# A 15-block expert layer: rows of all blocks but the last gathered during the last block, the last block's rows placed by 0/1 products

### What does this kernel compute?

```
def moe_ffn(h, router_w, router_b, w_gate, w_up, w_down):
    t = h.reshape(B * S, D)
    logits = (t @ router_w) + router_b
    top_v, top_i = lax.top_k(logits, TOP_K)
    top_p = jax.nn.softmax(top_v, axis=-1)
    combine = jnp.sum(jax.nn.one_hot(top_i, N_EXPERTS) * top_p[..., None], axis=1)
    for e in range(N_EXPERTS):
        out = out + combine[:, e:e + 1] * swiglu(t, w_gate[e], w_up[e], w_down[e])
...
x = x + gt2[:, None, :] * moe_ffn(h, ...)
return rmsnorm(x, final_norm_g)
```

### Which lines change?

Four things are done differently.

The share of the softmax is applied to expert rows in slot order, not to gathered rows in token order. After the scatter of tokens GpSimd scatters the eight columns of shares, 128 numbers of 4 bytes each, into a DRAM tensor `share` at `sidx` (slot number turned so that one partition's numbers are adjacent), waits for them after the load of block 1's rows, and loads them as `pslot`, 16 numbers per partition. `xg_first` counts both loads. `results` multiplies by `pslot` and `grow` in one instruction.

The gathers from `ys` begin when the stores of blocks 0 to 13 are done; block 14's rows of `ys` are zeroed at the start of the program. A token's second gather adds to its first in the DMA. The store of block 13 moves from t = 20 to t = 13 of block 14; block 14 has no store.

Block 14's rows reach their tokens by a product with a 0/1 matrix `picked`: VectorE compares the slot numbers with a ramp `iot` (in two goes, in block 14 at j = 1 and j = 6), TensorE turns the result at t = 20, ScalarE copies it. `rows(c)` adds the residual in the same PSUM bank by products with the identity. The gain row `fg` is turned at t = 20 too. `results` for block 14 is cut in two halves.

`combine` is then one addition of the PSUM rows to the gathered rows.

```diff
+sidx = sb("sidx", [2, 4], I32, stack=room)
+pslot = sb("pslot", [16], stack=room)
+iot = sb("iot", [P], stack=room)
...
+share = nc.dram_tensor("share", (16 * P, 1), F32, kind="Internal").ap()
...
+last_hot = xg[:, 1, 0:4 * P].rearrange("p (c s) -> p c s", c=4)
+picked = xg[:, 1, 4 * P:8 * P]
...
+if t == 0:
+    sp.dma_start(share.rearrange("(p n) o -> p (n o)", p=P), ZERO[:, 0:16])\
+        .then_inc(sem("xs_cleared"), 16)
+    sp.dma_start(ys[(NB - 1) * P:NB * P, :], ZERO).then_inc(sem("xs_cleared"), 16)
...
-if b and t == 20:
+if b and t == (20 if b < NB - 1 else 13):
...
-store_slots(NB - 1)
...
-pool.wait_ge(sem("xs_cleared"), 16 * NB)
+pool.wait_ge(sem("xs_cleared"), 16 * (NB + 2))
...
+pool.wait_ge(sem("p_ready"), 1)
+for c in range(4):
+    for k in range(2):
+        pool.indirect_dma_start(share[:], bass.IndirectOffsetOnAxis(ap=sidx[:, k, c:c + 1], axis=0),
+                                rt[:, 64 + 4 * k + c:65 + 4 * k + c], None).then_inc(sem("share_out"), 16)
...
-low_done(pool, NB * NT - 1)
+pool.wait_ge(sem("share_out"), 8 * 16)
+pool.dma_start(pslot[:], share.rearrange("(s b) o -> s (b o)", s=P)).then_inc(sem("xg_first"), 16)
...
-    pool.wait_ge(sem(f"y_out{parity}"), 16 * ((NB + 1 - parity) // 2))
-for c in range(4):
-    for k in range(2):
-        pool.indirect_dma_start(yg[:, c, k, :], None, ys[:],
-                                bass.IndirectOffsetOnAxis(ap=slots[:, k, c:c + 1], axis=0))\
-            .then_inc(sem(f"yg_in{c}"), 16)
+    pool.wait_ge(sem(f"y_out{parity}"), 16 * ((NB - parity) // 2))
+for pair in range(2):
+    for k, c in [(k, 2 * pair + q) for k in range(2) for q in range(2)]:
+        if k:
+            pool.wait_ge(sem(f"yg_in{c}"), 16)
+        pool.indirect_dma_start(htok[:, c, :], None, ys[:],
+                                bass.IndirectOffsetOnAxis(ap=slots[:, k, c:c + 1], axis=0),
+                                compute_op=ALU.add if k else ALU.bypass).then_inc(sem(f"yg_in{c}"), 16)
...
-def residual_in_tokens(c):
-    for k in range(DC):
-        ins = pe.transpose(ps[:, 2 + 2 * (c % 2) + k // 4, (k % 4) * P:(k % 4) * P + P],
-                           x[:, k, c * P:(c + 1) * P], C("ident"))
+def slots_turned():
+    pe.wait_ge(sem("sel_ready"), 5)
+    for c in range(4):
+        ins = pe.transpose(ps[:, 4, c * P:(c + 1) * P], last_hot[:, c, :], C("ident"))
...
-pe.wait_ge(sem("xg_first"), 16)
+pe.wait_ge(sem("xg_first"), 32)
...
+else:
+    feature_row(PR("fg", 0, DC), 0)
+    slots_turned()
...
-residual_in_tokens(0)
-residual_in_tokens(1)
-feature_row(PR("fg", 0, DC), 0)
-for c in (2, 3):
-    pe.wait_ge(sem("htok_ready"), 4 + c)
-    residual_in_tokens(c)
-pe.wait_ge(sem("htok_ready"), 10)
-for c in range(4):
+def rows(c):
+    for half in range(2):
+        if c == 0:
+            pe.wait_ge(sem("y_ready"), NB + half)
+        pe.matmul(ps[:, 2 * c + half, :], picked[:, c * P:(c + 1) * P],
+                  yb[:, 0, half * S:(half + 1) * S], start=True, stop=False)
+        for k in range(4 * half, 4 * half + 4):
+            ins = pe.matmul(ps[:, 2 * c + half, (k % 4) * P:(k % 4) * P + P],
+                            x[:, k, c * P:(c + 1) * P], C("ident"), start=False, stop=(k % 4 == 3))
+    ins.then_inc(sem("htok_done"), 1)
+pe.wait_ge(sem("htok_ready"), 7)
+rows(0)
+rows(1)
+rows(2)
+out_turned(0)
+rows(3)
+for c in range(1, 4):
...
+act.wait_ge(sem("logits_done"), 1)
+act.activation(iot[:], ps[:, 3, P:2 * P], ACT.Copy)
...
-def weighted(c):
-    act.wait_ge(sem(f"yg_in{c}"), 32)
-    act.wait_ge(sem("p_ready"), 1)
-    act.activation(yg[:, c, 0, :], yg[:, c, 0, :], ACT.Copy, scale=rt[:, 64 + c:65 + c])\
-        .then_inc(sem("y_weighted"), 1)
...
-mark(act.activation(sqj, yg[:, c, 0, :], ACT.Square, accum_out=rt[:, 80 + c:81 + c]), "act_step")
+mark(act.activation(sqj, htok[:, c, :], ACT.Square, accum_out=rt[:, 80 + c:81 + c]), "act_step")
...
-act.wait_ge(sem("xs_done"), 8 * 16)
-turned_rows(6, 2, htok[:, 0, :])
-turned_rows(7, 4, htok[:, 1, :])
-turned_rows(8, 0, frow[:, 1, :])
-turned_rows(9, 2, htok[:, 2, :])
-weighted(0)
-turned_rows(10, 4, htok[:, 3, :])
-weighted(1)
+turned_rows(6, 0, frow[:, 1, :])
+act.wait_ge(sem("htok_done"), 7)
+act.activation(picked, ps[:, 4, :], ACT.Copy).then_inc(sem("htok_ready"), 1)
...
-weighted(2)
...
-weighted(3)
...
-dve.wait_ge(sem("xs_cleared"), 16 * NB)
+dve.wait_ge(sem("xs_cleared"), 16 * (NB + 2))
...
-tt(rt[:, 68:72], four(2), rt[:, 64:68]).then_inc(sem("p_ready"), 1)
+link(tt(rt[:, 68:72], four(2), rt[:, 64:68]))
+low7 = pre[:, 0:8].bitcast(I32)
+high = pre[:, 8:16].bitcast(I32)
+flat = slots[:].rearrange("p k c -> p (k c)")
+link(dve.tensor_scalar(low7, flat, P - 1, 4, ALU.bitwise_and, ALU.logical_shift_left))
+link(dve.tensor_scalar(high, flat, 7, None, ALU.logical_shift_right))
+tt(sidx[:].rearrange("p k c -> p (k c)"), low7, high, ALU.bitwise_or).then_inc(sem("p_ready"), 1)
...
-dve.wait_ge(sem("htok_ready"), 5)
+if b == 0:
+    dve.wait_ge(sem("htok_ready"), 5)
+    dve.wait_ge(sem("xg_first"), 32)
...
-    tt(yb[:, b % 2, :], ps[:, 6:8, :].rearrange("p b n -> p (b n)"), grow[:])\
-        .then_inc(sem("y_ready"), 1)
+    stt(yb[:, b % 2, :], ps[:, 6:8, :].rearrange("p b n -> p (b n)"), pslot[:, b:b + 1], grow[:],
+        ALU.mult, ALU.mult).then_inc(sem("y_ready"), 1)
+def last_results(half):
+    dve.wait_ge(sem("tilem_done"), NT * NB - 2 + 2 * half)
+    dve.wait_ge(sem("y_out0"), 16 * (NB // 2))
+    stt(yb[:, 0, half * S:(half + 1) * S], ps[:, 6 + half, :], pslot[:, NB - 1:NB], grow[:, half * S:(half + 1) * S],
+        ALU.mult, ALU.mult).then_inc(sem("y_ready"), 1)
+def first_choice():
+    at = pre[:, 0:8]
+    link(dve.tensor_scalar(at, rt[:, 72:80], -float((NB - 1) * P), None, ALU.add))
+    for c in range(4):
+        ins = dve.tensor_scalar(last_hot[:, c, :], iot[:], pre[:, c:c + 1], None, ALU.is_equal)
+    ins.then_inc(sem("sel_ready"), 1)
+def second_choice():
+    dve.wait_ge(sem("sel_ready"), 4)
+    for c in range(4):
+        ins = stt(last_hot[:, c, :], iot[:], pre[:, 4 + c:5 + c], last_hot[:, c, :], ALU.is_equal, ALU.add)
+    ins.then_inc(sem("sel_ready"), 1)
...
-results(NB - 1)
+        if b == NB - 1 and j == 1:
+            first_choice()
+        if b == NB - 1 and j == 6:
+            second_choice()
+last_results(0)
+last_results(1)
...
-y = yg[:, c, 0, :]
-dve.wait_ge(sem("y_weighted"), c + 1)
-dve.wait_ge(sem("htok_ready"), (6, 7, 9, 10)[c])
-link(stt(y, yg[:, c, 1, :], rt[:, 68 + c:69 + c], y))
-tt(y, y, htok[:, c, :], ALU.add).then_inc(sem("z_ready"), 1)
+dve.wait_ge(sem("htok_done"), 7 + c + 1)
+dve.wait_ge(sem(f"yg_in{c}"), 32)
+tt(htok[:, c, :], ps[:, 2 * c:2 * c + 2, :].rearrange("p b n -> p (b n)"), htok[:, c, :], ALU.add)\
+    .then_inc(sem("z_ready"), 1)
...
-dve.wait_ge(sem("htok_ready"), 8)
+dve.wait_ge(sem("htok_ready"), 6)
...
-stt(yg[:, c, 1, :], yg[:, c, 0, :], rt[:, 88 + c:89 + c], frow[:, 1, :], ALU.mult, ALU.mult)\
+stt(yg[:, c, 1, :], htok[:, c, :], rt[:, 88 + c:89 + c], frow[:, 1, :], ALU.mult, ALU.mult)\
```

### What did one profiled run look like?

How to read it: one execution, slowest core, us unless ns; L and a number is a source line. 1 busy time by engine, 2 the same in 40 slices (tenths; PEclk the granted TensorE clock), 3 DMA queues, 4 the chain that set the end, 5 groups by cost and what they waited for, 6 DMA issues and landing times.

```text
span 1568.9 us, 22626 instructions
## 1 busy us (share of the span) xinstructions
PE 1510.3 (96%) x9030; PEld 1203.1 (77%) x9030; DVE 1161.9 (74%) x1425; ACT 787.1 (50%) x927; POOL 64.1 (4%) x50
## 2 busy tenths in 40 slices
PE   5999999999999999999999999899999999999993
PEld 3667877778888888886688778688888888888883
DVE  4879866676666665446578765689999999999984
ACT  3534246242222222224542364677777777777774
POOL 8200000000000000000000000200000000000001
PEclk9999999999999999999999999999999999999996
DMA  9453211446555554531211005399999999999975
GB/s 356 138 209 108 82 41 60 155 148 199 187 183 183 185 189 150 183 109 54 68 50 50 26 28 187 112 415 410 396 399 397 400 389 395 393 392 403 397 273 174
DMA packets 94599, 340.33 MB, mean 217 GB/s; under 512 B 10016, under 2 KB 14240, under 8 KB 91808
## 3 DMA queue, kind: packets, MB, share of 16 engines
q1 hardware_dynamic: 92048, 329.99, 57.2%
q0 software_dynamic: 2448, 8.91, 1.5%
HBM read 316.85 MB, written 22.02 MB: 216 GB/s over the span
## 4 chain that ended last, share of the span: by engine, by line
PE 88%; DVE 4%; DMA 4%; issue 1%; ACT 1%; POOL 1%; SPq 0%; POOLq 0%; DVEq 0%; ACTq 0%
PE ps L654 34%; PE ps L1250 10%; PE ps L1248 10%; PE ps L1249 10%; PE ps L964 2%; DMA scr<-in_ada 2%; PE ps L992 1%; DVE scr L1748 1%; PE ps L818 1%; PE ps L810 1%; PE ps L976 1%; DMA xs<-sq,slots 1%; PE ps L606 1%; PE ps L1076 1%; PE ps L1077 1%
## 5 line engine op out<-in xcount | busy, mean ns | idle before, releaser
L1745 DVE TENSOR_TENSOR wlm<-rawm,hlo 128x2048 fp32r<-128x2048 f32 x120 | 274.6, 2289 | 16.8 <-ACT hlo L1358 15.6
L1289 ACT ACTIVATE whi<-raw 128x1024 fp32r<-128x1024 f32 (+1 forms) x112 | 123.6, 1103 | 305.0 <-PE ps L654 260.3
L1358 ACT ACTIVATE hlo<-rawm 128x2048 fp32r<-128x2048 f32 x120 | 230.2, 1919 | 72.2 <-PE ps L1250 72.2
L654 PE MATMUL ps<-hhi,whi 128*128 128x512 f32 x624 | 252.2, 404 | 1.3 <-DVE wlo L1755 1.3
L1755 DVE TENSOR_TENSOR wlo<-raw,whi 128x1024 fp32r<-128x1024 f32 (+1 forms) x112 | 144.1, 1287 | 143.2 <-ACT whi L1289 141.0
L654 PE MATMUL ps<-hlo,whi 128*128 128x512 f32 x624 | 243.6, 390 | 0.0
L654 PE MATMUL ps<-hhi,wlo 128*128 128x512 f32 x624 | 243.6, 390 | 0.0
L1249 PE MATMUL ps<-wlm,xgh 128*128 128x512 f32 x480 | 186.8, 389 | 0.0
L1745 DVE TENSOR_TENSOR wlm<-rawm,whm 128x2048 fp32r<-128x2048 f32 x60 | 137.4, 2291 | 25.7 <-ACT whm L1358 25.7
L654 PEld LDWEIGHTS ps<-hhi,whi 128*128 128x128 f32 x624 | 117.3, 188 | 38.1 <-issue 12.6
L1248 PE MATMUL ps<-hlo,xgh 128*128 128x512 f32 x360 | 141.6, 393 | 1.5 <-ACT xgh L1667 1.5
(11 more groups left out here) (327 smaller groups left out, 2534.5 us busy)
## 6 DMA issues: line engine op xcount, KB each, us to landing
rawm<-in_wm SPq DMA_DIRECT2D x360, 512.0 KB, 8.0
raw<-in_w SPq DMA_DIRECT2D x96, 512.0 KB, 3.6
adah<-in_ada SPq DMA_DIRECT2D x56, 512.0 KB, 4.4
scr<-in_ada SPq DMA_DIRECT2D x20, 1024.0 KB, 6.0
raw<-in_w SPq DMA_DIRECT2D x16, 704.0 KB, 4.2
xs<-scr SPq DMA_DIRECT2D x15, 512.0 KB, 5.7
ys<-yb SPq DMA_DIRECT2D x15, 512.0 KB, 8.9
xg<-xs SPq DMA_DIRECT2D x13, 512.0 KB, 7.5
```

The source lines that it names most:

```text
L654: ins = pe.matmul(ps[:, b, :], a, r[:, k0 + k, :], start=(start and first and k == ks[0] and n == 0), stop=(stop and last and k == ks[-1] ...
L1289: act.activation(whi[:, slot, 0:width], raw[:, slot, 0:width], ACT.Copy).then_inc(sem("hi_ready"), 1)
L1358: act.activation(hi_pair(q), raw_pair(q), ACT.Copy).then_inc(sem("him_ready"), 1)
L1745: return dve.tensor_tensor(out, a, b, op)
```

### How long did it take before?

| | us |
|---|---|
| three runs: lowest, median, highest | 1568.59, 1572.52, 1574.78 |
| the profiled execution | 1571.0 |
| its span, from the first to the last instruction | 1568.9 |
| TensorE busy in it | 1510.3 (96%) |
| VectorE busy | 1161.9 (74%) |
| ScalarE busy | 787.1 (50%) |
| GpSimd busy | 64.1 (4%) |

### What was expected?

TensorE, holding 88% of the chain of waits, was taken as the bound. Profiled 1571.0 us +11 (stall) +1.6 (cold clock) +1.3 (twelve transposes) +2.5 (late weights) -10.6 (tail) gave 1577 us, range 1564 to 1589.

### What happened to the run time?

Change in run time: +0.72%.

The changed kernel takes 1585.71 us in the median (seven runs, 1581.37 to 1587.14); the kernel before, timed beside it, 1574.78 (seven runs, 1568.59 to 1578.09). The ratio is 1.0072, with an interval of [1.0055, 1.0088]: slower by 8.7 to 13.9 us. The forecast was 1577, in a range of 1564 to 1589 that holds the result.

What follows compares the result with a forecast made beforehand.

Steps and rivals of the forecast that it cites:

- The share scatters: Start of expert stage, block 0's t = 20: eight hindered share issues delay `xg` and `pslot`, stalling TensorE 11 us (6.5 to 22.5).
- The rule by which I stepped the issues: GpSimd's share issues: each starts 0.30 us after the last, ends 0.84 us after the VectorE subtraction under which it starts.
- Rival 1: Block 0: each small share write takes a queue turn, 0.4 us each; stall 22.5 us, time 1588; chance 0.17.
- Rival 3: Block 0: VectorE does not hinder GpSimd's share issues, eight fit in 10 us; time 1562; chance 0.10.
- The cold clock: After block 0's stall TensorE returns at 1.2 GHz; some 3 us at half speed lose 1.6 us (0 to 3).
- The tail: From last expert product to the end: 25.8 us against 36.4, 10.6 us less (bounds 7 and 12.5).
- rival 4: End of kernel: adding gathers take 16 us or more each, the tail waits for them; time 1583; chance 0.04.
- Rival 5: Block 14: five gather issues before the last subtraction each hold VectorE 0.84 us; time 1580; chance 0.04.
- Weights late in block 14: Block 14: store moved to t = 13 and gathers sharing DMA engines delay the last weight tiles; 2.5 us (0 to 7).
- SP's stop: Block 14: SP waits near 10 us at the moved store, with tiles 13 to 19 behind it; 0.3 us in all.
- Rival 2: Block 14: all eight gathers reach the queue ahead of tile 23, block ends 7 us late; time 1582; chance 0.11.
- VectorE's selection: Block 14: nine operations, up to 2.3 us, hidden under `tokens` and VectorE's waits; 1 us if that cover were gone.

### Why was the prediction right and where it failed?

**The share scatters: right.** Forecast: issues of 2 us and more to 1042.4, `xg` at 1042.7, a stall of 11 us. Measured: to 1042.93, 1042.95, and 9.7 (10.7 by the wait's own row). `pslot` landed at 1053.3 instead of 1054.5. The rule by which I stepped the issues holds for all of them, each held one ending 0.82 to 0.85 us after its subtraction; what I tied it to, two SBUF inputs, was too narrow. That their end came out within half a microsecond is partly luck: one more issue of the token scatter was held (1022.62, 2.82 us), so the first share issue started at 1025.74 and not at 1023.1, and two of the eight, not one, fell into gaps. Rival 1, a queue turn per small write, is out: the last share lands 6.8 us after its issue, with the DMA engines full, not 19. The Trainium skill's page "DMA: Bandwidth & Descriptors", section on queues, rings and completion order, pointed the same way, as by it a DMA engine drains a whole packet of descriptors before it turns to another queue. No row shows the packets themselves. Rival 3, no hindrance, is out by the issues and by the wait.

**The cold clock: right**, 1.6 forecast, some 1.8 measured; with the stall 12.6 against 11.9 (10.0 against the trace without shares).

**The tail: right**, 25.8 forecast, 25.9 measured. No gather was late in it, so rival 4 is out as I put it: the adding gathers were slow, but what waited was the weights. Rival 5 is out: VectorE's 120 subtractions have a mean of 2.29 us, as ever. The Trainium skill's "SBUF — State Buffer", section "Who interferes with whom", by which the second of the two to issue fully blocks, differs from these traces there: a subtraction that starts under an issue is not lengthened.

**Weights late in block 14: mis-sized**, 2.5 forecast, bounds 0 and 7; 11.35 measured (40.55 less the 29.2 with the store at t = 20). The mechanism was named; three parts of it were too small.

- SP's stop: I let the tiles "about catch up" and took 0.3. Alone it cost 2.45. I saw that nothing was issued for 10 us, but let tile 13 land in 3.6 us and the others follow 1.28 us apart. With the gathers held, the eleven tiles took 5.5 to 12.0 us to land: what the engines moved around block 13's rows before, at 311 to 375 GB/s, had to go later, and in a stage where they run at 410 GB/s nothing gives that back quickly.
- The gathers beside the tiles: with plain rows 3.4 (35.05 less 31.65). I counted four gathers before the last tile; six were issued before it landed.
- The adding: 5.5. I gave an adding gather between one and two times the landing of a plain one and asked only whether the tail would wait; the same factor, 0.37 against 0.19 us of an engine per packet, was paid by the tiles behind it. The wait that follows brought TensorE's last stretch at half speed, 2.8 of the 5.5, which I had not counted at all.

These are sums of differences along one path (stop, then plain gathers, then adding); without SP's stop TensorE waits for no tile. Rival 2 was the right kind, a starved last tile, with a price of 7 where 11.35 came: it too counted plain rows.

**VectorE's selection: put at nothing**, 1.3 measured. I let it lie under `tokens` and VectorE's waits, and named 1 us if that cover were gone. The cover was not enough even where no tile was late.

The likeliest outcome, a change within 0.5%, was wrong by the weights: with 11.35 and 1.3 in place of 2.5 the sum is +16 on the profiled run, which is what its span shows. That the range holds the time is luck: its upper edge was rival 1's, and rival 1 did not come. And all that I had named as signs of being right came true (issues, stall, clock, SP's silence, tail), as none of them looked at the last tiles.

What stays open: the timed difference is 11 us, the profiled one 15.3; the shares cost 9.4 us in time (1.0072 less 1.0012), 11.9 by the trace of before and 10.0 by the one without shares. The spread of single runs, some 6 us, covers both. Single traces differ as much ahead of the change: the first issue of the token scatter starts at 1008.81 in the changed kernel and at 1014.28 with the store by GpSimd, whose code is the same up to there.

### What carries over to other kernels?

An instruction that waits on the queue that issues the weights is charged for everything behind it: give the store another issuer, or leave it where its data are ready when it comes up. Before traffic is moved beside a stream, count it in time of the DMA engines, by the kind of row, and ask how much of the stream is behind schedule just then; here SP's stop alone cost 2.5 us, the gathers behind an unbroken stream nothing that TensorE waited for, and both together 11.4. And a small transfer costs its latency twice when it is written, awaited and read back (here 7 us for the last 512 bytes of shares and 5.5 us for the 8 KB read back), so a value that is already in the right order on chip is better applied there.

### What was not expected of the hardware?

- A gather that adds occupies a DMA engine 0.37 us per packet, nearly all of them rows of 4 KB; a plain one 0.19.
- A GpSimd DMA issue that starts under a VectorE operation with one input, in SBUF, ends 0.83 us after that operation, as under one with two there; under one that reads PSUM it keeps its 0.95. The subtraction is not lengthened by an issue (2.29 us); the one-input operation took 1.35 to 1.43 us instead of 1.23 in three of the four cases in which it started under one.
- A 512 KB store lands in 2.9 us behind SP's stop and in 7.6 to 9.6 us among tiles (the thirteen stores before it; 8.3 with the store at t = 20): the early store bought its quick landing with the stop.
